# ScalarE's order in a slot: the inverse's evictions ahead of tap, walk copies and SiLU

## The edit

On ScalarE, the block that evicts the inverse's step moves from behind the chunk's first tap, the walk's copies, the SiLU and the decays to the head of the slot. The other engines' programs, all instructions and all waits stay as they are; only the order on ScalarE differs.

```diff
                 for b in range(-2, 17):
                     for j in range(24):
 
+                        n, what = a_step(*prev(b, j, 1))
+                        if what == "D":
+                            ...
+                            e.activation(out=decT[:]..., in_=ps[:, 512 * 5:512 * 7], func=AF.Exp).then_inc(s_aS, 1)
+                        elif what == "Qt":
+                            e.wait_ge(s_aPE, A_PE[n, "Qt"])
+                            e.copy(out=Q0[:]..., in_=psb[7].bitcast(BF)[:, 0:1024]).then_inc(s_aS, 1)
+                        elif what and what[0] == "L" and what != "L5":
+                            k = int(what[1]) + 1
+                            if k < 5:
+                                e.wait_ge(s_aPE, A_PE[n, "P%d" % k])
+                                e.copy(out=Pb[k % 2][:]..., in_=psb[5]).then_inc(s_aS, 1)
+                            e.wait_ge(s_aPE, A_PE[n, "Q%d" % k])
+                            e.copy(out=Qb[k % 2][:]..., in_=psb[6]).then_inc(s_aS, 1)
+                        elif what == "W":
+                            ...
+                        elif what == "X":
+                            ...
+
                         for c in P_END.get(prev(b, j, 1), []):
                             ...
                             e.activation(out=acc[CONVN[c] % 2][:, 0:w], in_=bk[:, 3:3 + w], func=AF.Copy, ...).then_inc(s_tap, 1)
 
                         n, t, h = b, j // 3, b % 8
                         if 0 <= n <= 15 and j % 3 == 1:
                             ... ubf
                         if 0 <= n <= 15 and j % 3 == 2:
                             ... Sb
 
                         for c in P_END.get(prev(b, j, 3), []):
                             ... SiLU
                         for c in P_END.get(prev(b, j, 7), []):
                             ...
                         if slot(b, j) - 1 in D_AT:
                             decays(*D_AT[slot(b, j) - 1])
 
-                        n, what = a_step(*prev(b, j, 1))
-                        if what == "D":
-                            ...
-
                         if slot(b, j) in C_SG:
                             ...
```

More of the change, by code:

```diff
@@ L828, in _ @@
                     for j in range(24):
+                        n, what = a_step(*prev(b, j, 1))
+                        if what == "D":
+                            e.wait_ge(s_aPE, A_PE[n, "D"])
+                            if n:
+                                e.wait_ge(s_aG, A_POOL[n - 1, "decC"])
+                                if n > 8:
+                                    e.wait_ge(s_aD, A_DVE[n - 1, "aq"])
+                            e.activation(out=decT[:].rearrange("p t n -> p (t n)"), in_=ps[:, 512 * 5:512 * 7], func=AF.Exp).then_inc(s_aS, 1)
+                        elif what == "Qt":
+                            e.wait_ge(s_aPE, A_PE[n, "Qt"])
+                            e.copy(out=Q0[:].rearrange("p t n -> p (t n)"), in_=psb[7].bitcast(BF)[:, 0:1024]).then_inc(s_aS, 1)
+                        elif what and what[0] == "L" and what != "L5":
+                            k = int(what[1]) + 1
+                            if k < 5:
+                                e.wait_ge(s_aPE, A_PE[n, "P%d" % k])
+                                e.copy(out=Pb[k % 2][:].rearrange("p t n -> p (t n)"), in_=psb[5]).then_inc(s_aS, 1)
+                            e.wait_ge(s_aPE, A_PE[n, "Q%d" % k])
+                            e.copy(out=Qb[k % 2][:].rearrange("p t n -> p (t n)"), in_=psb[6]).then_inc(s_aS, 1)
+                        elif what == "W":
+                            e.wait_ge(s_aPE, A_PE[n, "W"])
+                            e.copy(out=Wb[:].rearrange("p t n -> p (t n)"), in_=psb[7][0:64, :]).then_inc(s_aS, 1)
+                            e.wait_ge(s_aPE, A_PE[n, "X1"])
+                            e.copy(out=X1T[:].rearrange("p t n -> p (t n)"), in_=psb[6][0:64, :]).then_inc(s_aS, 1)
+                            if n >= 2:
+                                e.wait_ge(s_um, bt_no(n - 2, 7))
+                            e.copy(out=X11[n % 2][:], in_=XD[n % 2][0:64, :, :]).then_inc(s_aS, 1)
+                        elif what == "X":
+                            e.wait_ge(s_aPE, A_PE[n, "X"])
+                            e.wait_ge(s_aS, A_ACT[n, "Xc"])
+                            e.copy(out=XD[n % 2][0:64, :, :].rearrange("p t n -> p (t n)"), in_=psb[7][0:64, :]).then_inc(s_aS, 1)
                         for c in P_END.get(prev(b, j, 1), []):
```

## The computation

```python
m = jnp.where(strict, jnp.einsum("bnhik,bnhjk->bnhij", kb, k) * decay, 0.0)
tinv = lax.linalg.triangular_solve(eye + m, eye, left_side=True, lower=True, unit_diagonal=True)
...
def step(s, xs):                      # the walk over the chunks
    u = u0_c - w_c @ s
    o = qd_c @ s + aqk_c @ u
    s = s * gl_c + kd_c.T @ u
```

## Baseline

| | |
|---|---|
| time, median of 2 | 1382.52 us (1382.31 to 1382.72) |
| profiled execution: time, span | 1383.08 us, 1381.4 us |
| PE / DVE / ACT / POOL busy | 79% / 63% / 41% / 44% |
| spans of the 8 cores | 1372.2 to 1381.4 us |
| granted TensorE clock by core | 0.909 to 0.923 |

### Its profile

One profiled execution on the slowest core, in us unless ns is written; L12 is line 12 of the kernel. 1 busy time (PEld: TensorE's weight loads), 2 busy tenths in 40 slices (PEclk: granted clock), 3 DMA queues, 4 the chain that ended last, 5 costly groups with the idle time before them and its releaser, 6 DMA issues. The chain is left out here.

```text
span 1381.4 us, 32705 instructions; the slowest of 8 cores (1372.2 to 1381.4 us)
## 1 busy us (share of the span) xinstructions
PE 1085.2 (79%) x11260; PEld 644.3 (47%) x11260; DVE 873.8 (63%) x1616; ACT 569.0 (41%) x1228; POOL 613.1 (44%) x663
## 2 busy tenths in 40 slices
PE   1677877887888798867788888888966888599994
PEld 0345543553544465444455555555654444244442
DVE  0245478778868857787867667576452265447777
ACT  0344443443443345433444444444432365233333
POOL 3032177677756825646532414335232001346653
PEclk9888997996997999999999999999987999699998
DMA  9961230230131133112122222312256948966762
GB/s 141 160 102 17 54 49 16 32 57 17 24 58 23 33 53 56 36 32 38 32 39 41 44 38 48 66 33 51 46 101 115 158 75 146 207 199 240 243 214 113
DMA packets 56064, 112.15 MB, mean 81 GB/s; under 512 B 21072, under 2 KB 35792, under 8 KB 53072
## 3 DMA queue, kind: packets, MB, share of 16 engines
q0 software_dynamic: 23712, 66.79, 29.3%
q1 hardware_dynamic: 32192, 43.28, 10.1%
HBM read 156.38 MB, written 21.07 MB: 128 GB/s over the span
## 5 line engine op out<-in xcount | busy, mean ns | idle before, releaser
L653 PE MATMUL ps<-t 128*128 128x345 bf16 (+3 forms) x2496 | 502.4, 345 | 68.2 <-DVE t L1093 33.7
L653 PEld LDWEIGHTS ps<-t 128*128 128x128 bf16 x2496 | 234.4, 103 | 216.6 <-issue 79.1
L1093 DVE SCALAR_TENSOR_TENSOR t<-ps,t 128x342 f32<-128x342 f32 (+1 forms) x360 | 204.6, 568 | 82.5 <-ACT t L863 67.7
L1145 DVE SCALAR_TENSOR_TENSOR t<-t 128x1024 f32<-128x1024 f32 x120 | 163.8, 1365 | 4.7
L210 POOL DMA_DIRECT2D t<-w_blk x76 | 46.1, 606 | 259.3 <-PE ps L653 174.7
L1582 PE MATMUL ps<-t 128*128 128x512 bf16 x576 | 133.2, 387 | 3.6 <-DVE t L1767 3.6
L871 ACT CAST t<-t 128x128 bf16<-128x128 f32 x128 | 38.1, 298 | 204.4 <-DVE t L1017 204.2
L1289 POOL TENSOR_SCALAR t<-t 128x128 f32<-128x128 f32 x120 | 114.1, 951 | 13.1 <-POOL t L1291 11.4
L1269 POOL TENSOR_TENSOR t<-t 128x342 bf16<-128x342 bf16 (+1 forms) x72 | 57.4, 797 | 138.5 <-ACT t L887 135.1
L868 ACT ACTIVATE t<-ps,t 128x128 bf16<-128x128 f32 x128 | 47.0, 367 | 146.1 <-PE ps L617 146.0
L1017 DVE SCALAR_TENSOR_TENSOR t<-t,ps 128x128 f32<-128x128 f32 x128 | 44.0, 344 | 99.4 <-PE ps L620 98.8
(11 more groups left out here) (254 smaller groups left out, 2012.1 us busy)
## 6 DMA issues: line engine op xcount, KB each, us to landing
t<-w_blk POOLq DMA_DIRECT2D x76, 512.0 KB, 5.3
t<-xres SPq DMA_DIRECT2D x18, 512.0 KB, 5.3
t<-sdelta SPq DMA_DIRECT2D x16, 512.0 KB, 7.5
odelta_s<-t SPq DMA_DIRECT2D x16, 512.0 KB, 3.6
y<-t SPq DMA_DIRECT2D x8, 1024.0 KB, 4.0
t<-w_out POOLq DMA_DIRECT2D x3, 2048.0 KB, 27.7
t<-xo POOLq DMA_DIRECT2D x2, 2364.0 KB, 66.6
t<-ck POOLq DMA_DIRECT2D x4, 1024.0 KB, 9.4
```

The lines of the kernel that those rows point to most:

```text
L653: ins = e.matmul(out=psb[ci % 2][:, 0:n_], lhsT=wt(w)[:, k, :], rhs=m[:, k, c0:c0 + n_], start=k == 0, stop=k == 15)
L1093: ins = e.scalar_tensor_tensor(out=av[:, 0:w], in0=bk[:, q:q + w], scalar=pv[:, PV_QW + 4 * fc + q:PV_QW + 4 * fc + q + 1], in1=av[:, 0:w] ...
L1145: o.inc(e.scalar_tensor_tensor(out=hv, in0=src, scalar=cw, in1=hv, op0=ALU.mult, op1=ALU.add))
```

## Timing with the edit

The edit hardly moved the run time (+0.44%).

The changed kernel took 1389.4 us (median of 13 runs) against 1383.3 us (12 runs of the kernel before): the ratio is 1.0044, 95% interval 1.0029 to 1.0058. It is 0.4% slower, where 0.6% faster was forecast. In some executions of these kernels the cores of one die ran at a lower clock and took longer; the ratios leave these out, the medians do not. The profiled execution took 1387.4 us, with a span of 1385.5 us on core 4; the clock granted to TensorE was 0.909 to 0.918 on the eight cores (0.909 to 0.923 before).

The account below looks back on a forecast made before the run. From about 90 to 1030 us no engine was taken as full; TensorE loses time in short waits. Terms of -22, +9 and +5 us sum to -8 us: 1374 us, 0.6% less, range 1357 to 1391 us.

Parts of the forecast that it names:

- The gain: Inverse's levels: most of TensorE's 44.7 us of waits for second evictions ends earlier; half counted, -22 us.
- the next link of the walk: L605, already holding TensorE 24.8 us: TensorE reaches it sooner, so not all of the 44.7 us comes back.
- later first taps: First taps, put later on ScalarE, free the projection's banks later: +5 us, an estimate.
- the charge for the exponential: Decay's exponential, 17 times, ahead of the state copy: up to 2.3 us each, 39 us in all; charged 0.5 each, +9 us.
- one path behind the exponential: State copy to next state product: delayed up to 2.3 us, but the copy waits for VectorE anyway, 1.86 us in one slot.
- The strongest way to the other side: The exponential's whole 39 us reaches the walk, the levels give only 22 us: about 1400 us; no separate chance given.

## Afterwards

### Why the prediction was wrong

The main cause of the outcome: the decays' exponential, with its table load, was put ahead of the first tap of its slot. Moved to the head alone, it made the kernel 32.4 us slower (1415.0 us, ratio 1.0235); everything else of the change, without it, made it 25.7 us faster (1357.0 us, ratio 0.9815). The sum, +6.7 us, is close to the measured +6.1 us.

**The gain was there.** The prediction said that most of the 44.7 us in which TensorE waited for a level's second eviction would go, and that half of it, 22 us, would be left after the next link of the walk had taken its share. It took off 5 us for later first taps, which leaves 17 us. The wait went to 1.4 us, and the gain with the exponential left in its old place was 25.7 us, 9 us more. What took the rest was only in part what was named: in that kernel TensorE's wait for the state copy ahead of a tile's first link (L605) rose from 31.0 to 41.6 us, but its waits for the walk's other copy (L620) and for VectorE's eviction of a level (L769) rose as much, from 2.1 to 13.8 and from 0.5 to 13.2 us. A part of the gain may be the clock, which in blocks 0 to 15 stood at 0.50 for 140 us before and for 121 us there, mean of the eight cores; no run separates it.

**The step that failed is the charge for the exponential**, "I charge 0.5 us each, an estimate: +9 us". It measured 32.4 us, and even with the whole "+5 us" for later first taps beside it the prediction had only 14. The sign of the forecast hangs on this term alone: -25.7 + 9 would still have been a gain.

- The prediction followed one path behind the exponential, the state copy, and left out the other. Part of the loss did go by that path. With the exponential alone in front, mean of the eight cores, TensorE waits in blocks 1 to 8 and 14 for the state copy, 1.0 to 1.9 us a block (0 to 0.8 before); blocks 0 to 8 and 14 lose 11.8 us together, not far from the 9 us charged. In three of them, 6, 8 and 14, a tap stands between as well, and with it put ahead some 3 us a block came back. Blocks 9 to 13 lose 20.9 us, and there TensorE waits at the transposes of the output: 3.6 us instead of 0.9 in blocks 10 to 13 and 7.1 instead of 5.1 in block 9. This is the path that was left out.
- It starts at the first tap, ScalarE's first step of the convolution on a projection chunk, which was priced as freeing a bank later. What it does first is to release VectorE. In block 12 of the changed kernel (core 4) VectorE waited 2.43 us for it, and behind it in VectorE's program lay the normalisation that the output's transposes need; TensorE stood 3.64 us for them, where it had stood 0.93 us. The order was to be seen before the change, in the same block: the tap at 829.92 us, VectorE's own taps at 832.00, the normalisation at 833.16 and the transposes at 833.73 with a wait.
- That the order of these two is the cause was shown by moving the exponential only behind the first tap, with the state copy still behind both: the kernel took 1361.6 us (ratio 0.9851), and some 27 us of the loss returned. To the 1357.0 us with the exponential in its old place some 5 us are left, uncertain by about 4 by the intervals of the two ratios. They are not the whole price of the state copy, since with the tap run ahead, in idle time, the copy comes earlier too.
- The cost of standing at the head is not only the 1.28 + 1.02 us of work. ScalarE runs its program in order, so it also waits there: 51.9 us ahead of the table loads in the whole span, where it had been 3.7 us. The Trainium skill says the same of the engine ("PSUM — Partial Sum Buffer", section "Engine vs sequencer instructions": the queues of ScalarE, VectorE and GpSimd are strictly first in, first out); this trace agrees. In block 12 ScalarE idled 2.64 us, and the tap behind the wait, which before the change ran 1.4 us ahead of the walk's state update, now ran 2.5 us behind it. In these runs the wait cost only what it held back: with the exponential behind the tap ScalarE still waited 36.5 us ahead of the table loads, in the kernel that was 1.5% faster than before.
- The clock was not in the sum at all. After the 3.64 us stall TensorE ran over 3 us at a granted clock of 0.50, and the stretch from the walk's first link to its second (L605 to L616) took 3.66 us instead of 2.27. That is a third of the 4.1 us lost in that block. Without the stall there was no dip: with the exponential behind the tap it was 1.00 throughout the slot, and on every core through blocks 10 to 14, where the changed kernel had 3.4 us at 0.50 in each. The Trainium skill's page "TensorE: Matmul & The Clock Gate", section "What's actually happening", names these two levels, 1.2 and 2.4 GHz, with the lower one after idle time; the trace agrees.

**Where in the kernel it happened.** The exponential stands in one slot of each of the blocks -1 to 15, but only in nine of them, 6 to 14, is there a first tap behind it. With the exponential alone in front these nine blocks lose 29.2 us and blocks 0 to 5 and 15 together 1.9 us. The output is computed and normalised in blocks 8 to 15, so both hold in 8 to 14, and there lies most of the loss; block 15, with an output but no tap in that slot, loses nothing. One average charge for 17 exponentials hid that.

**The strongest way to the other side** was named as the exponential, but through the walk, and at 1400 us. The exponential it was. The measured 1389.4 us lie inside the range of 1357 to 1391 us, but on the side that was not forecast, and that they lie inside is partly luck: the gain was 9 us larger and the exponential's cost 23 us larger than in the sum.

### What to carry to other kernels

An instruction at the head of an in-order queue brings its wait along, so before moving one forward ask, for each of its places in the loop apart, whether what it waits for is already there, and what ready work it will hold back. Follow that work through the other engines' programs to the next thing TensorE waits for; it was in the costliest blocks not the nearest consumer (the state copy) but one two steps away (tap, VectorE, transposes). A block of five kinds of eviction is five changes: one of them, split off, turned 0.4% slower into 1.9% faster.

### What the runs showed of the hardware

- A stall of 3.6 us can cost more than itself: in the changed kernel the granted clock was at 0.50 for over 3 us after it (841 to 844 us on core 4), and the work behind it took 1.4 us longer. With a stall of 0.93 us in the same place it stayed at 1.00.
- A table load took 1283 ns each time, and the exponential began 0.01 us behind its end (835.29 + 1.28, then 836.58 us). The Trainium skill's page "ScalarE: Activation LUTs", section "What ACT_TABLE_LOAD costs", has the same 1283 ns and a drain of about 1380 ns beside it; in these traces no such gap stands between the load and the activation (0.2 us over all 17), nor, in the kernel before, ahead of the load (the state copy ended at 832.47 us, the load began at 832.49), so here the switch to the exponential cost 1.28 us.
- Work put forward need not cost anything even where it holds up the next link: the inverse's step W has three copies, now ahead of the walk's copy. Slot 19 got 1.1 us longer in the late blocks and slot 20 1.0 us shorter, so nothing was lost over the two; that TensorE would have waited in slot 20 anyway is an explanation that no run tested.
